# A retrieval layer that moves sixteen gathered rows from eight partitions to sixteen others

**Profile.** One profiled execution on the slowest core, in us unless ns is written; L12 is line 12 of the kernel. 1 busy time (PEld: TensorE's weight loads), 2 busy tenths in 40 slices (PEclk: granted clock), 3 DMA queues, 4 the chain that ended last, 5 costly groups with the idle time before them and its releaser, 6 DMA issues.

```text
span 707.7 us, 7124 instructions; the slowest of 8 cores (650.5 to 708.3 us)
## 1 busy us (share of the span) xinstructions
PE 587.3 (83%) x2102; PEld 283.9 (40%) x2102; DVE 527.9 (75%) x1241; ACT 205.6 (29%) x448; POOL 314.4 (44%) x272
## 2 busy tenths in 40 slices
PE   7999999995999989687787878878995785667677
PEld 4777776784565544232222322223553220111011
DVE  6486799978968788785968778656337879687565
ACT  5586787642121303020020202001233030202002
POOL 5423443225444455364653535446225466445340
PEclk8999999998999999999999999999998798855669
DMA  8999999999999999999999999999998999999995
GB/s 251 352 378 396 414 383 320 355 346 331 424 420 421 421 422 420 420 422 421 421 422 421 422 420 422 422 420 417 419 359 323 426 419 422 421 420 422 420 422 205
DMA packets 44037, 279.26 MB, mean 395 GB/s; under 512 B 5792, under 2 KB 6304, under 8 KB 12640
## 3 DMA queue, kind: packets, MB, share of 16 engines
q0 software_dynamic: 36800, 261.37, 90.7%
q1 hardware_dynamic: 7200, 17.45, 7.4%
HBM read 278.54 MB, written 0.26 MB: 394 GB/s over the span
## 4 chain that ended last, share of the span: by engine, by line
PE 33%; DMA 31%; DVE 21%; issue 8%; ACT 3%; POOL 1%; SPq 1%; POOLq 0%; DVEq 0%; ACTq 0%
DMA uv<-experts,expert 25%; PE ps L1473 9%; DVE gain L993 6%; DMA uv<-experts,expert_uv 4%; PE ps L1294 3%; PE ps L1258 3%; PE ps L1259 3%; PE ps L1479 3%; PE ps L1260 3%; DVE w_lo L818 2%; PE ps L1367 2%; DMA raw<-stream 2%; DVE diag L1014 2%; PE ps L1410 2%; PE ps L1317 1%
## 5 line engine op out<-in xcount | busy, mean ns | idle before, releaser
L522 POOL DMA_INDIRECT uv<-experts,expert x186 | 224.4, 1206 | 239.5 <-PE ps L1473 138.1
L1473 PE MATMUL ps<-uv,diag 128*128 128x512 f32 x512 | 248.9, 617 | 55.2 <-DVE diag L1014 54.0
L993 DVE CUSTOM_DVE_ANT_0 gain<-uv,h_sb 128x1024 f32<-128x1024 f32 x192 | 234.8, 1223 | 55.5 <-DMA uv<-experts,expert 55.4
L1473 PEld LDWEIGHTS ps<-uv,diag 128*128 128x128 f32 x512 | 90.8, 192 | 195.7 <-DVE diag L1014 127.5
L624 ACT ACTIVATE act_v<-dot 128x1 f32<-128x1 f32 x192 | 38.8, 202 | 360.0 <-DVE dot L993 359.7
L1479 PE MATMUL ps<-uv,diag 128*64 128x512 f32 x256 | 95.4, 842 | 46.2 <-DVE diag L1014 45.5
L500 POOL DMA_INDIRECT raw<-pairs,pair_row x57 | 68.2, 1197 | 117.1 <-DVE w_lo L818 48.9
L818 DVE TENSOR_TENSOR w_lo<-raw,w_hi 128x1024 fp32r<-128x1024 f32 x72 | 85.4, 1220 | 22.8 <-ACT w_hi L572 21.9
L572 ACT ACTIVATE w_hi<-raw 128x1024 fp32r<-128x1024 f32 x72 | 75.1, 1061 | 22.0 <-PE ps L1260 15.5
L1014 DVE TENSOR_SCALAR diag<-ident,act_v,gate 128x128 f32<-128x128 f32 x128 | 45.2, 353 | 34.6 <-ACT act_v L624 34.6
L1479 PEld LDWEIGHTS ps<-uv,diag 128*64 128x64 f32 x256 | 15.9, 169 | 119.5 <-DVE diag L1014 114.1
(11 more groups left out here) (241 smaller groups left out, 578.9 us busy)
## 6 DMA issues: line engine op xcount, KB each, us to landing
raw<-stream SPq DMA_DIRECT2D x10, 512.0 KB, 11.2
gb<-ln_gb SPq DMA_DIRECT2D x8, 384.0 KB, 10.0
uv<-experts,expert POOLq DMA_INDIRECT x186, 16.4
keys<-keys SPq DMA_DIRECT2D x2, 1024.0 KB, 9.5
bias_bc<-bias_rows SPq DMA_DIRECT2D x4, 256.0 KB, 16.5
raw<-pairs,pair_row POOLq DMA_INDIRECT x57, 11.9
ws_rows<-ws_rows SPq DMA_DIRECT2D x1, 768.0 KB, 27.4
x_sb<-x_win SPq DMA_DIRECT2D x1, 512.0 KB, 4.3
```

The lines of the kernel that those rows point to most:

```text
L522: pool.indirect_dma_start(uv[:, n % UV, :], None, a[f"experts{layer}"], bass.IndirectOffsetOnAxis(expert[:, s:s + 1], 0), bounds_check=EXP ...
L993: nc.vector.tensor_tensor_reduce(gain[:], uv[:, r, 0:D], h[:], 1.0, 0.0, ALU.mult, ALU.add, dot[:, s:s + 1]).then_inc(dot_done, 1)
L1473: mm = nc.tensor.matmul(ps[:, ACC + half, :], diag[:, at_diag, :], uv[:, r, D + half * HALF:D + (half + 1) * HALF], start=s == 0, stop=last)
```

**Starting point.**

| | us |
|---|---|
| median of three runs | 711.33 |
| lowest and highest run | 710.07, 717.47 |
| time of the profiled execution | 710.65 |
| its span on the slowest core, by the page | 707.7 to 708.3 (the busy times below are of the core with 708.3 us) |
| PE busy | 587.3 (83%) |
| DVE busy | 527.9 (75%) |
| ACT busy | 205.6 (29%) |
| POOL busy | 314.4 (44%) |
| queue of POOL's DMAs | 36,800 packets, 261.37 MB, 90.7% of 16 engines' span |

**Task.**

```python
q = (hf @ w_query + b_query).reshape(T, PEER_HEADS, 2, PEER_DK_HALF)
scores = jnp.einsum('thpd,hpnd->thpn', q, sub_keys)
top_v, top_i = lax.top_k(scores, PEER_TOPK)
...
expert = (ia * PEER_NKEYS + ib).reshape(T, PEER_HEADS * PEER_TOPK)
gate = jax.nn.softmax(cand_v, axis=-1)
...
u_sel, v_sel = jnp.take(u_table, eb, axis=0), jnp.take(v_table, eb, axis=0)
act = gelu(jnp.einsum('td,tkd->tk', xb, u_sel)) * gb
out = jnp.einsum('tk,tkd->td', act, v_sel)
```

**Change tried.** Layer 0 gets a 129th slot. The tokens on partitions 12 to 15 and 44 to 47 leave out two of their experts in the ordinary slots (columns 120 and 121 of `expert`: the index gets `EXPERTS` added, which is out of bounds, so no row moves, and the gate becomes 0). The 16 rows left out are gathered in one extra slot, number 121 (`EXTRA_AT`), whose index column is 128. Only 16 partitions have a valid index in it: 64, 68, ... 92 and 0, 4, ... 28 (`SHED_ROWS`). Ordinary slots from 122 on use the column one below their number (`column`).

- DVE, slot 60 (`shed_maps`): two 128x128 maps, `shed_to` (token to new partition) and `shed_from` (back), in buffers no longer used.
- DVE, slot 102, the last step of `unit_part`: a copy of the two index columns, and the addition.
- DVE, slot 105 (`shed_gates`): the same for the gates.
- PE, after slot 106: three products with `shed_to`, one of four columns (indices and gates) and two of 512 (`h` to the new partitions, kept in banks 4 and 5).
- DVE, after the dot of slot 108 (`shed_index`): four small operations write column 128 of `expert` and `gate`.
- POOL: the gather of slot 121 waits for these (`shed_done` at 3).
- Slot 121: the dot reads `h` from PSUM (`h_shed`), and the diagonal is built from `shed_from`, which sends the products back to their tokens.
- SP loads one more small constant, `shed`, 128x6. A semaphore that nothing used is gone, and `swap_mm` is now `moved_mm`.

```diff
+COLS = [PEER_HEADS * TOPK, PEER_HEADS * TOPK // COPIES]
+EXTRA_AT = 121
+SLOTS = [COLS[0] + 1, COLS[1]]
+SHED_TOKENS = (slice(12, 16), slice(44, 48))
+SHED_COLS = slice(COLS[0] - TOPK // 2, COLS[0] - TOPK // 2 + 2)
+SHED_ROWS = ((64, 80), (16, 0))
+SHED_MAPS_AT, SHED_MM_AT, SHED_INDEX_AT = 60, 106, 108
...
+        def column(layer, s):
+            if layer == 1 or s < EXTRA_AT:
+                return s
+            return COLS[0] if s == EXTRA_AT else s - 1
...
+                elif layer == 0 and s == EXTRA_AT:
+                    pool.wait_ge(shed_done, 3)
...
-                    expert[:, s:s + 1], 0), ...
+                    expert[:, col:col + 1], 0), ...
...
+                    if layer == 0:
+                        seq.link(nc.vector.tensor_copy(moved[:, 0:2], expert[:, SHED_COLS]))
+                        seq.link(nc.vector.tensor_scalar(expert[:, SHED_COLS], expert[:, SHED_COLS], shed[:, 4:5],
+                                                         None, ALU.add))
...
+            def shed_maps():
+                dve.wait_ge(qT_mm, PEER_HEADS)
+                seq.wait()
+                seq.add(nc.vector.tensor_scalar(shed_to, ident[:], 0.0, None, ALU.mult))
+                seq.link(nc.vector.tensor_scalar(shed_from[:], ident[:], 0.0, None, ALU.mult))
+                def every_fourth(m, row):
+                    return m.rearrange("p (a b) -> p a b", b=4)[:, row // 4:row // 4 + 4, 0]
+                for i, tokens in enumerate(SHED_TOKENS):
+                    for slot in range(2):
+                        seq.add(nc.vector.tensor_copy(every_fourth(shed_to, SHED_ROWS[slot][i]), ident[:, tokens]))
+                    seq.add(nc.vector.tensor_tensor(shed_from[:, tokens], every_fourth(ident[:], SHED_ROWS[0][i]),
+                                                    every_fourth(ident[:], SHED_ROWS[1][i]), ALU.add))
+            def shed_gates():
+                nc.vector.tensor_copy(moved[:, 2:4], gate[:, SHED_COLS]).then_inc(shed_done, 1)
+                dve.wait_ge(shed_done, 1)
+                seq.link(nc.vector.tensor_scalar(gate[:, SHED_COLS], gate[:, SHED_COLS], shed[:, 5:6], None, ALU.mult))
+            def shed_index():
+                dve.wait_ge(moved_mm, 2)
+                seq.wait()
+                for k, to in enumerate((expert, gate)):
+                    seq.add(nc.vector.scalar_tensor_tensor(moved[:, 4 + k:5 + k], ps[:, 0, 2 * k:2 * k + 1], shed[:, 0:1],
+                                                           shed[:, 2 + k:3 + k], ALU.mult, ALU.add))
+                seq.wait()
+                for k, to in enumerate((expert, gate)):
+                    ins = nc.vector.scalar_tensor_tensor(to[:, COLS[0]:COLS[0] + 1], ps[:, 0, 2 * k + 1:2 * k + 2],
+                                                         shed[:, 1:2], moved[:, 4 + k:5 + k], ALU.mult, ALU.add)
+                    ins.then_inc(shed_done, 1)
...
+                    nc.vector.tensor_tensor_reduce(gain[:], uv[:, r, 0:D], h_shed if extra else h[:], 1.0, 0.0, ALU.mult, ALU.add,
...
+                    nc.vector.tensor_scalar(diag[:, (s0 + s) % DIAGS, 0:cols], shed_from[:] if extra else spread,
+                                            act_v[:, s:s + 1], gate[:, col:col + 1], ALU.mult, ALU.mult).then_inc(diag_done, 1)
...
+                    if layer == 0 and s == SHED_MM_AT:
+                        pe.wait_ge(shed_done, 1)
+                        pe.wait_ge(score_done, PEER_HEADS - 1)
+                        nc.tensor.matmul(ps[:, 0, 0:4], shed_to, moved[:, 0:4], start=True, stop=True,
+                                         skip_group_check=True)
+                        for half in range(HALVES):
+                            mm = nc.tensor.matmul(ps[:, 4 + half, :], shed_to, h[:, half_cut(half)], start=True, stop=True,
+                                                  skip_group_check=True)
+                        mm.then_inc(moved_mm, 1)
```

More of the change, by code:

```diff
@@ L112 @@
 QUARTER = D // COPIES
-SLOTS = [PEER_HEADS * TOPK, PEER_HEADS * TOPK // COPIES]
-UNITS = [n // TOPK for n in SLOTS]
+COLS = [PEER_HEADS * TOPK, PEER_HEADS * TOPK // COPIES]
+EXTRA_AT = 121
+SLOTS = [COLS[0] + 1, COLS[1]]
+UNITS = [n // TOPK for n in COLS]
+SHED_TOKENS = (slice(12, 16), slice(44, 48))
+SHED_COLS = slice(COLS[0] - TOPK // 2, COLS[0] - TOPK // 2 + 2)
+SHED_ROWS = ((64, 80), (16, 0))
+SHED_MAPS_AT, SHED_MM_AT, SHED_INDEX_AT = 60, 106, 108
 SLOT0 = [0, SLOTS[0]]
@@ L145 @@
 OWN_OUT, OWN_TURN, OWN_TURNED, OWN_SCORE, OWN_SCORED = 1, 2, 3, 4, 5
-CONSTS = 4
+CONSTS = 5
 ATT_ROWS = 5
@@ L225, in build @@
         bias_hl = take("bias_hl", [P, HALF], F32R)
-        expert = take("expert", [P, PEER_HEADS * TOPK], U32)
+        expert = take("expert", [P, SLOTS[0]], U32)
         expert_uv = take("expert_uv", [P, SPLIT, 2], U32)
-        gate = take("gate", [P, PEER_HEADS * TOPK])
+        gate = take("gate", [P, SLOTS[0]])
+        shed = take("shed", [P, 6])
+        moved = take("moved", [P, 6])
         gate_sum = take("gate_sum", [P, PEER_HEADS])
@@ L322, in piece_cut @@
             return slice(piece * PIECE, (piece + 1) * PIECE)
+        shed_to, shed_from = q_sb[:, 0, 0:P], mask
+        h_shed = ps[:, 4:6, :].rearrange("p a c -> p (a c)")
         own_hT = hT[:, 0:PAIRS, :].rearrange("p c (j t) -> p c j t", t=OWN)
@@ L338, in build @@
         out_bias_in = sem("out_bias_in")
-        v_scaled = sem("v_scaled")
         attT_high_done = sem("attT_high_done")
         x_move_done = sem("x_move_done")
+        shed_done = sem("shed_done")
         y_scaled = sem("y_scaled")
@@ L435, in _ @@
             sp.wait_ge(hi_done, LOADS_AFTER)
-            for to, name in ((iota, "iota"), (role, "role"), (sink, "sink"), (q_bias, "q_bias")):
+            for to, name in ((iota, "iota"), (role, "role"), (sink, "sink"), (q_bias, "q_bias"), (shed, "shed")):
                 sp.dma_start(to[:], a[name]).then_inc(const_in, DONE)
@@ L506, in gather @@
                 n = SLOT0[layer] + s
+                col = column(layer, s)
                 if s == 0:
@@ L992, in experts @@
                         dve.wait_ge(dot_done, s0 + s)
-                    nc.vector.tensor_tensor_reduce(gain[:], uv[:, r, 0:D], h[:], 1.0, 0.0, ALU.mult, ALU.add,
+                    extra = layer == 0 and s == EXTRA_AT
+                    col = column(layer, s)
+                    nc.vector.tensor_tensor_reduce(gain[:], uv[:, r, 0:D], h_shed if extra else h[:], 1.0, 0.0, ALU.mult, ALU.add,
                                                    dot[:, s:s + 1]).then_inc(dot_done, 1)
@@ L1004, in experts @@
                             unit_gate(layer, u + 1)
+                            if layer == 0 and u + 2 == UNITS[0]:
+                                shed_gates()
+                    if layer == 0 and s == SHED_MAPS_AT:
+                        shed_maps()
+                    if layer == 0 and s == SHED_INDEX_AT:
+                        shed_index()
                     if layer == 0 and s == BIAS_MASK_AT:
@@ L1013, in experts @@
                         dve.wait_ge(slot_done, s0 + s - DIAGS + 1)
-                    nc.vector.tensor_scalar(diag[:, (s0 + s) % DIAGS, 0:cols], spread, act_v[:, s:s + 1],
-                                            gate[:, s:s + 1], ALU.mult, ALU.mult).then_inc(diag_done, 1)
+                    nc.vector.tensor_scalar(diag[:, (s0 + s) % DIAGS, 0:cols], shed_from[:] if extra else spread,
+                                            act_v[:, s:s + 1], gate[:, col:col + 1], ALU.mult, ALU.mult).then_inc(diag_done, 1)
             dve.wait_ge(x_in[0], DONE)
@@ L1111, in _ @@
                     dve.wait_ge(ext_stats_done, 1)
-                    dve.wait_ge(swap_mm, 1)
+                    dve.wait_ge(moved_mm, 1)
                     seq.add(nc.vector.tensor_tensor(ext_sum[:], mean_var[:, 1, :], ps[:, 2, 0:2], ALU.add))
@@ L1613, in _ @@
                                               mean_var[:, 1, :], start=True, stop=True, skip_group_check=True)
-                    mm.then_inc(swap_mm, 1)
+                    mm.then_inc(moved_mm, 1)
                 if g == 3:
@@ L1788, in rel_buckets, with shed_columns @@
     return buckets((key_at[None, :] - own[:OWN, None]).astype(np.int32))
+def shed_columns():
+    import numpy as np
+    to = np.zeros((P, 6), np.float32)
+    for slot, rows in enumerate(SHED_ROWS):
+        for row in rows:
+            to[row:row + 16:4, slot] = 1
+    to[:, 2] = EXPERTS * (to[:, 0] + to[:, 1] == 0)
+    for tokens in SHED_TOKENS:
+        to[tokens, 4] = EXPERTS
+    to[:, 5] = to[:, 4] == 0
+    return to
 def kernel(**inputs):
@@ L1841 @@
         "sink": np.repeat(w["att_sinks"][0].reshape(2, 2, 2, 2).transpose(3, 1, 2, 0).reshape(COPIES, LOGITS), OWN, axis=0),
+        "shed": shed_columns(),
         "ffn0": w["norm_ffn_g"][0],
@@ L1892 @@
         if twin:
-            kept = ("role", "pair_at", "ident", "experts0", "experts1")
+            kept = ("role", "shed", "pair_at", "ident", "experts0", "experts1")
```

8 lines of the change are left out of this document (4 added, 4 removed).

**Predicted.** The prediction took one late DMA engine of 16 to bound layer 0. 2.9 us from layer 0 plus 1.1 from layer 1, added work at 0, made 4.0 us: 711.33 to 707.3 us, range 705.4 to 712.2.

**Outcome.** The edit hardly moved the run time (-0.42%).

The changed kernel takes 708.35 us (median; 707.56 to 709.87). The ratio to the kernel before, run beside it on the same chip, is 0.9958 with an interval of 0.9940 to 0.9977: 3.0 us faster, and somewhere between 1.6 and 4.3 us. The forecast was 707.3 us and 4.0 us faster. By the bound of 1% that is "within 1%", and the change is nevertheless a gain: the interval leaves 1 out. A few executions of any kernel here run in a slower state, in which a die's cores take longer at a lower clock; the ratios leave them out, the medians in us don't.

The account below looks back on a forecast made before the run.

Parts of the forecast that it names:

- One engine, and which one: Layer 0's gathers: one late DMA engine of 16 holds the eight shed partitions; its load falls by 4.48 us.
- The drain ahead of layer 1: Sign of a right forecast: the one-engine DMA drain of 535 to 537 us, before layer 1, is gone.
- DVE takes over the tail: Last slots of layer 0: DVE, at 1.76 us per slot, becomes the bound, so the layer ends 2.9 us earlier, not 4.5.
- The covers: Added work beside layer 0's loop is hidden by slack: taken as 0, at most 8 us without slack.
- DVE waiting for PE at slot 108: Sign that the covers are wrong, at layer 0's slot 108; the working expected no wait or some tenths of a us.
- the term of nothing: The 0 us taken for all the added work beside the loop.
- Layer 1's 1.1 us: Start of layer 1: the late engine's smaller backlog gives back 1.1 of up to 1.6 us more.
- rival 2: Only layer 0's 2.9 us stays, as a second engine is equally late in layer 1: 708.4 us; chance 0.16.
- Rival 1: Another engine is the late one, so the extra slot only adds 0.37 us: 711.7 us; chance 0.18.
- rival 3: DVE and PE pay 1 to 3 us for added work around slots 106 to 108: 709.3 us; chance 0.08.
- The range's lower end: 705.4 us: the late engine's full 4.48 us gained, and the 1.3 us by which runs of one kernel differ.

Follow-up runs that it names:

- Three other sets of partitions: The changed kernel shedding partitions 8-11 and 40-43, 28-31 and 60-63, or 92-95 and 124-127 instead: 711.72, 711.80 and 713.34 us.
- the earlier relief: The changed kernel leaving out the experts of columns 112 and 113 instead of 120 and 121, extra slot still number 121: 707.06 us, ratio 0.9945 to before.
- the extra slot alone: The changed kernel with the extra slot and its preparation, but nothing left out in the ordinary slots: 712.99 us, ratio 1.0039 to before.
- the late constant: The changed kernel with the constant `shed` loaded with the attention's rows after the gated MLP, not in the front: 707.6 us, ratio 0.9957 to before.
- the last kernel above: The changed kernel with shed columns 112 and 113, `shed` loaded late, and the `ws_rows` reduction moved to the mixer's U half: 706.55 us, ratio 0.9932 to before.

**Why the prediction was right, and where it was not.**

**One engine, and which one: right.** Three other sets of partitions bring nothing; this one 2.8 us, and the increments show the one late share and its eight partitions directly. The drain ahead of layer 1 is gone on core 0, which was the sign named; it is no sure one, as core 6 of the same execution, whose first gather waits until 536.94, still shows 33 and 16 GB/s in the two half microseconds from 537. Windows of core 0 of the changed kernel, columns as in the earlier trace rows:

```profile
480.00:500.00 20.00, 19.22 (x62) 7.26 (x62) 13.20 (x28) 6.15 (x14) 15.35 (x14) 1.00 1.00 390
...
520.00:530.00 10.00, 8.99 (x74) 5.21 (x70) 3.09 (x8) 2.62 (x5) 2.97 (x3) 1.00 1.01 420
532.00:534.00 2.00, 2.00 (x8) 0.72 (x8) 1.79 (x10) 1.05 (x2) 0.81 (x1) 1.00 0.96 401
534.00:536.00 2.00, 2.00 (x22) 1.34 (x20) 1.86 (x12) 0.33 (x1) 0.51 (x2) 1.00 0.74 188
...
696.00:697.00 1.00, 1.00 (x5) 0.20 (x4) 0.81 (x2) 0.16 (x1) 0.00 (x0) 1.00 0.22 90
697.00:698.00 1.00, 0.52 (x4) 0.20 (x4) 0.73 (x3) 0.30 (x2) 0.00 (x0) 1.00 0.06 25
```

**DVE takes over the tail: right, and so was its size.** Ten dots 1.76 us apart, the last at 489.05 as worked out, PE's end at 493.0 for 492.9, and layer 0 shorter by 2.8 for 2.9 us. That the engine itself had 4.48 us to give is borne out by the earlier relief (4.24). At slot 122 the last increment is 0.1 to 0.6 us behind the fifteenth on the cores of the first profile: the lead has shrunk to about nothing, as forecast.

**The covers: right for layer 0.** The maps took 0.8 us for 2.3, PE's three products 1.94 for 2.1, the gather of slot 121 waited for its buffer only, and the middle is 40.20 us before and after on every core whose clock held. The sign "DVE waiting for PE at slot 108" did show, with 0.45 us, in the "some tenths" that the working allowed; it was made up, as slot 119 stands at 473.22. For the whole time the term of nothing is less sure: the extra slot alone cost at least 1.2 us, of which layer 0 shows 0.2.

**Layer 1's 1.1 us: this step missed.** The prediction took the late engine to be behind by the drain of 535 to 537 us when layer 1's first gather comes, with up to 1.6 us to give back, and kept 1.1, because the other engines "stood idle until 537". Take the cores whose clock held in the middle: six of the two profiles of before have a mean of 169.25 us in layer 1, eight of the changed kernel with the early and the late constant 168.83: 0.4 us, with cores of one kernel 0.7 us apart. The changed kernel's second profile has a mean of 168.75, where 168.0 was due if the 1.1 us were there. The three wrong places don't gain it either (means of 168.9 to 169.8). So the failed term is this backlog, and the traces show why it was too large.

First, the drain hardly overlaps the gather. Core 0 of the kernel before issues the first gather at 535.54, and its rows begin to move about 1.5 us later, when the drain ends (the last two columns are DMA share and GB/s):

```profile
536.54:537.04 0.50, 0.50 (x8) 0.32 (x6) 0.46 (x2) 0.13 (x1) 0.00 (x0) 1.00 0.04 16
537.04:537.54 0.50, 0.50 (x8) 0.36 (x6) 0.47 (x5) 0.00 (x0) 0.00 (x0) 1.00 1.28 262
```

In the changed kernel they begin about 1.5 us after the issue too (533.20 on core 0):

```profile
534.20:534.70 0.50, 0.50 (x8) 0.33 (x6) 0.46 (x2) 0.13 (x1) 0.00 (x0) 1.00 0.32 131
534.70:535.20 0.50, 0.50 (x8) 0.36 (x6) 0.47 (x5) 0.00 (x0) 0.00 (x0) 1.00 1.45 246
```

Second, the increments. On core 0 before, the fourteenth of the first gather comes 5.30 us after the issue, the fifteenth 6.30 and the last 6.36: a second engine is as late as the first, and both by 1.1 us at most. Where all 16 are on record, the last comes after 5.9 to 6.4 us before (four cores of the two profiles) and after 5.3 to 5.8 in the changed kernel (four). So some 0.7 us is given back at the first gather there, though the late constant's profile has 5.9 and 7.3. At the sixth it is gone: the last increment stands 18.8 to 19.2 us after the first issue before, 18.9 to 19.8 in the changed kernel (eight cores each). What takes it away is not shown.

Third, layer 1 makes a lag of its own. On core 0 before, the last increment is 0.06 us behind the fifteenth at its sixth gather and 1.91 at its last; in the changed kernel the last gather has 0.5 to 1.9 us, from core to core. Relief in layer 0 can't reach that.

The windows show where the delayed weights went. Before, core 0:

```profile
480.00:500.00 20.00, 17.14 (x48) 6.21 (x49) 11.93 (x23) 3.95 (x11) 9.86 (x10) 1.00 1.02 420
...
520.00:530.00 10.00, 10.00 (x88) 6.10 (x86) 2.33 (x6) 1.18 (x4) 2.96 (x3) 1.00 0.85 320
532.00:534.00 2.00, 1.48 (x10) 0.93 (x11) 1.09 (x6) 0.38 (x1) 0.00 (x0) 1.00 1.01 426
534.00:536.00 2.00, 2.00 (x7) 0.69 (x7) 1.79 (x12) 0.70 (x2) 0.46 (x1) 1.00 0.30 127
...
698.00:699.00 1.00, 1.00 (x4) 0.38 (x2) 1.00 (x2) 0.00 (x0) 0.00 (x0) 1.00 0.24 98
```

From 480 to 500 us the changed kernel moves 390 GB/s instead of 420, as in the crowd the gathers wait for buffers that DVE and PE haven't freed, and the weights are queued behind them. That is made up in what was a pause from 520 to 530 us (420 instead of 320), and so it costs the attention nothing; but the engines stay busy until about 534 us, as before, while layer 1's first gather is now issued at 533.20. One could blame this late filling for the missing 1.1 us; the records speak against it. The fourteenth increment of the first gather comes 5.2 to 5.5 us after its issue in both kernels, on the four cores each with all 16 on record. The kernel with the earlier relief has no such hole (399 to 430 GB/s in windows of 2 us from 480 to 500) and takes 168.5 to 168.8 us in layer 1 on the cores whose clock held, but with the late constant in addition it has none either (406 to 442 GB/s) and takes 168.7 to 169.0. At the end DMA falls to 90 GB/s at 696 us, to 98 at 698 before: some 2 us earlier, about what the first gather moved (2.34 us on this core). The thin tail of a late engine behind it is still there.

**The sum.** 2.8 + 0.4 = 3.2 us for 4.0; measured 3.0 with 1.6 to 4.3 us. That is rival 2's number, 708.4 us. Its cause is there in part: a second engine as late as the first stands at the head of layer 1 on core 0 before, but at the end of the layer one engine is alone again. Rival 1 is out, and so is rival 3 in layer 0, where PE ended at 493.0. (The range's lower end adds up to 711.33 - 4.48 - 1.3 = 705.55 us, not 705.4; nothing hangs on it.) With 1.6 to 4.3 us measured, the number alone tells neither 3.2 from 4.0 us nor the forecast from rival 2; the stretches and increments do.

**What to carry to other kernels.**

Where DMA is at a full share, look at whether a slot's last piece comes late while the mean share stays full, and at how far the last of the 16 increments is behind the fifteenth: if far, one engine bounds the stage, and some rows moved from its partitions are worth what many spread over all would be. Put the relief far enough ahead of the end for the next engine in the chain to work off the crowd that it releases: eight slots earlier took 1.5 us more off layer 0 here. And before counting on a backlog that is carried into the next stage, look at when that stage's first rows begin to move: a drain that is over by then gives nothing back.

**What the runs showed of the hardware.**

**The late engine belongs to fixed partitions, and its lag comes in steps.** All four computing cores gain in layer 0 when 12 to 15 and 44 to 47 shed (by 2.4 to 3.0 us each); with the other three sets the cores lie between 1.0 us under and 2.5 us over before, with means of 0.8 over to 0.1 under. On core 0 before, the last increment's lag grows by 0.97 to 0.98 us at each of the gathers that land at 330.7, 376.4, 422.1 and 467.8 us, 3.0 to 3.3 us after an 8 KB instruction packet starts (327.7, 373.4, 419.1, 464.5). In the changed kernel the last such packet of layer 0 starts at 455.3, and the step comes at 458.3. A packet at 424.9 us before has no step of the last increment behind it. That the packets cause the steps, and why always on one engine, no run shows.

**A dip of TensorE's clock in the middle.** Windows of core 6 of the changed kernel; the eighth column is the granted clock:

```profile
514.00:516.00 2.00, 1.14 (x6) 0.55 (x4) 1.78 (x9) 1.66 (x10) 1.26 (x2) 1.00 1.00 418
516.00:518.00 2.00, 1.55 (x12) 0.97 (x12) 0.95 (x5) 1.01 (x3) 0.06 (x1) 0.92 1.02 422
518.00:520.00 2.00, 2.00 (x16) 1.57 (x16) 0.58 (x2) 1.36 (x4) 0.00 (x0) 0.50 1.01 414
520.00:522.00 2.00, 2.00 (x18) 1.13 (x16) 0.00 (x0) 0.37 (x1) 0.00 (x0) 0.73 1.02 418
```

At 0.50, 1.2 GHz, for some 3.4 us, behind a stretch in which PE was busy for 1.14 of 2 us. The middle is then 41.67 us on this core, and 40.2 on the other three. Of the two profiles of before one has it on two cores, the other on none; of the two of the changed kernel one on one core and one on three; the last kernel above has it on three. So up to 1.4 us of the slowest core's time can come and go with the kernel unchanged, nearly half of what this change is worth: a few runs' medians a microsecond apart say nothing here, and the stretch of the layer that was changed, whose mean over four cores repeats to 0.04 us (0.2 us with the earlier relief), says much.
